# A two-layer decoder step on 8 cores: packed table transfers, scaled weights instead of scaled context, and a last tile in two halves

## What was changed

- The gains are joined to the first part of x; rope, q_rope, kv_gain, turn_sum and new_mask become one transfer (tables), ident, select, flags, state and bias another (fixed). The queue's order changes: the fifth convolution unit now stands before wuk, wuv and wukT.
- The tables land in scratch, the gathers of cache rows wait for tables_loaded, and the second gather also for tile kv3.
- The gain is multiplied into wkv (wkv_scaled) and no longer into each context block. ScalarE runs a Square before its data is there, and TensorE runs 22 products of ones first.
- The store of the tails has its own semaphore and buffer; the high and low splits around the o stage, at its boundary and at that of oc are put in another order.
- t1_1 is made by halves of its columns in two PSUM banks, the left half closing first; the last squares are scaled beforehand, and the left store of y is issued by ScalarE.

```diff
-        + feed("f1", 1) + ["t1_1"])
+        + feed("f1", 1) + ["t1_1", "t1_2"])
...
             for i in range(4):
-                two = slice(2 * i, 2 * i + 2)
-                sp.dma_start(x0[:, two, :], x[:, two, :]).then_inc(x_part_loaded[i], 16)
+                first, last = N_GAINS * (i > 0) + 2 * NT * i, N_GAINS + 2 * NT * (i + 1)
...
+            sp.dma_start(fixed[:], a["fixed"]).then_inc(fixed_loaded, 16)
             conv_unit(0)
             conv_unit(1)
+            sp.dma_start(scratch[:, 0:N_TABLES], a["tables"]).then_inc(tables_loaded, 16)
             sp.dma_start(wuq, rows3(a["wuq"], 3)).then_inc(wuq_loaded, 16)
-            sp.dma_start(ident[:], a["ident"]).then_inc(ident_loaded, 16)
-            sp.dma_start(state, rows3(a["state"], NCH)).then_inc(state_loaded, 16)
-            sp.dma_start(rope, a["rope"].rearrange("p (b s c) -> p b s c", b=4, s=2)).then_inc(att_loaded, 16)
...
-            for u in (2, 3):
+            sp.dma_start(mask, a["mask"]).then_inc(mask_loaded, 16)
+            for u in (2, 3, 4):
                 conv_unit(u)
             sp.dma_start(wuk.rearrange("p k m -> p (k m)"), a["wuk"]).then_inc(attw_loaded, 16)
...
-            for u in (4, 5):
-                conv_unit(u)
+            conv_unit(5)
...
-            pool.wait_ge(att_loaded, 16 * 8)
+            pool.wait_ge(tables_loaded, 16)
             gather_rows(0)
+
+            pool.wait_ge(tile_full, T["kv3"] + 1)
             pool.wait_ge(attw_loaded, 48)
             gather_rows(1)
...
+            pool.wait_ge(ss_ready, 8)
+            step(pool.tensor_tensor(n_ss(6), n_ss(6), n_ss(8), ALU.add))
+            step(pool.tensor_scalar(n_ss(6), n_ss(6), EPS, None, ALU.add))
             pool.wait_ge(ss_ready, 9)
-            step(pool.tensor_tensor(n_ss(6), n_ss(6), n_ss(8), ALU.add))
             step(pool.tensor_tensor(n_ss(6), n_ss(6), n_ss(9), ALU.add))
-            token_scale(6, 9)
+            step(pool.tensor_tensor(t_rstd(6), n_ss(6), exponent[:], ALU.pow), t_rstd_ready)
...
+            pe.wait_ge(ones_set, 1)
+            for i in range(WARM):
+                pe.matmul(bank("ct")[:, 0:P], ones[:], ones[:], start=True, stop=True)
...
-                pe.wait_ge(xc_ready, b + 1)
+                pe.wait_ge(xc_loaded[b], 16)
                 for k in range(KD):
-                    ins = mm(bank(t)[:, 0:KV], xc[:, b, k, :], wkv[:, k, :], k, KD)
+                    if b == 0 and k % 4 == 0:
+                        pe.wait_ge(wkv_ready, k // 4 + 1)
+                    ins = mm(bank(t)[:, 0:KV], xc[:, b, k, :], wkv_scaled[:, k, :], k, KD)
...
+                    if t == "t1_1":
+
+                        for half, name in enumerate(("t1_1", "t1_2")):
+                            some = slice(2 * P * half, 2 * P * half + 2 * P)
+                            if q == 0 and half:
+                                open_tile(name)
+                            for k in range(QUAD):
...
+                                pe.matmul(bank(name)[:, some], high[:, row, :], w_high[:, k, some], start=row == 0, stop=False)
+                                pe.matmul(bank(name)[:, some], high[:, row, :], w_low[:, k, some], start=False, stop=False)
+                                ins = pe.matmul(bank(name)[:, some], low[:, row, :], w_high[:, k, some], start=False, stop=last and k == 3)
+                            if last:
+                                close(name, ins)
...
+            act.wait_ge(spare_set, 1)
+            step(act.activation(spare[:, 0:1], spare[:, 1:2], ACT.Square))
...
-                        act.wait_ge(stored, 32)
+                        act.wait_ge(kv_stored, 16)
...
-            split_highs(3)
+            split_highs(4)
             act.wait_ge(y_whole, 1)
...
+            act.wait_ge(tails_stored, 16)
+            boundary(1, 5, 7)
...
             act.activation(h[:, 0:WIDE], by_token[0], ACT.Copy, scale=t_rstd(6)).then_inc(left_out_ready, 1)
+            act.wait_ge(left_out_ready, 1)
+            act.dma_start(a["y"][:, 0:WIDE], h[:, 0:WIDE]).then_inc(y_stored, 16)
...
+            def scale_weights(i):
+                some = slice(4 * i, 4 * i + 4)
+                dve.wait_ge(wkv_loaded[i], 16)
+                dve.tensor_tensor(wkv_scaled[:, some, :], wkv[:, some, :], across(gains_of(0)[:, some], KV), ALU.mult).then_inc(wkv_ready, 1)
...
-                dve.tensor_tensor(xc[:, b], xc[:, b], across(gains_of(0), P), ALU.mult).then_inc(xc_ready, 1)
...
-            split_lows(1)
-            x_split_low(0, 0, 4, Y[:, 0:4, :], 2)
             full("cc")
             step(dve.tensor_copy(n_scale, bank("cc")[:, 0:4]), free("cc"))
...
+            x_split_low(0, 0, 4, Y[:, 0:4, :], 2)
             outputs(3)
+            split_lows(1)
...
-            boundary(1, "o", None, 4)
+            boundary(1, "o", None, 3, (4, 6))
```

More of the change, by code:

```diff
@@ L89 @@
 SLOTS, HIGHS = 12, 5
+WARM = 22
 USED = {1: 1, 2: 0, 3: 1, 4: 1, 5: 0}
@@ L120 @@
 PLAN = plan_slots()
-G_V, G_Q, G_TAP, N_GAINS = 7, 64, 67, 79
+G_V, G_Q, G_TAP, N_GAINS = 7, 64, 67, 80
+N_FIXED = P + S + 2 + 2 * NS * NCH + GR
+N_TABLES = 4 * 2 * ROPE + P + R + P + NS * P
 def build(nc, a):
@@ L157, in build @@
         h = sb("h", [P, D])
-        full_room = sb("full_room", [P, 2 * D])
+        input_room = sb("input_room", [P, N_GAINS + 2 * D])
+        gains, full_room = input_room[:, 0:N_GAINS], input_room[:, N_GAINS:]
         x_room = sb("x_room", [P, 4 * D])
@@ L181, in build @@
         bank = lambda t: psum[:, T[t] % BANKS, :]
+        part = parts(fixed)
+        ident, select, flags = part(P), part(S), part(2)
+        state = rows3(part(2 * NS * NCH), NCH)
+        bias = part(GR)
         slots = [slot_room[:, UNIT * i:UNIT * (i + 1)] for i in range(SLOTS)]
         lows = [halved(f"low{i}", "slot_room", UNIT * i, UNIT) for i in range(SLOTS)]
-        highs = [halved(f"high{i}", "high_room", UNIT * i, UNIT) for i in range(4)] + [halved("high4", "full_room", 0, UNIT)]
+        highs = [halved(f"high{i}", "high_room", UNIT * i, UNIT) for i in range(4)] + [halved("high4", "input_room", N_GAINS, UNIT)]
         x_high = [halved(f"x_high{i}", "x_room", 2 * D * i, KD, P) for i in range(2)]
@@ L200, in build @@
         wuq = rows3(early(3 * D), 3)
+        wkv_scaled = rows3(hid_room[:, 4 * 4 * KV:4 * 4 * KV + KD * KV], KD)
         cqn = early(QR)
@@ L234, in build @@
         mask = part(KEYS)
-        tails = part(6 * NCH).rearrange("p (c i t) -> p c i t", c=NCH, i=3)
+        tails = sb("tails", [P, 6 * NCH])[:].rearrange("p (c i t) -> p c i t", c=NCH, i=3)
         part = parts(high_room[:, 3 * UNIT:4 * UNIT])
@@ L254, in build @@
         sample_y = part(NCH * NS * TD)
+        part = parts(scratch)
+        rope = part(4 * 2 * ROPE).rearrange("p (b s c) -> p b s c", b=4, s=2)
+        q_rope, kv_gain, turn_sum = part(P), part(R), part(P)
+        new_mask = rows3(part(NS * P), NS)
         line = scratch[0:1, 0:512]
@@ L275, in build @@
         t_rstd = lambda n: small[:, 80 + n:81 + n]
-        spare = small[:, 96:98]
+        spare = sb("spare", [P, 2])[:]
         conv_segments = lambda x: x.rearrange("p (s t) -> p s t", s=NS)
@@ L298, in build @@
         rows_loaded = [sem(f"rows_loaded{s}") for s in range(NS)]
-        stored = sem("stored")
+        kv_stored = sem("kv_stored")
+        tails_stored = sem("tails_stored")
         v_stored = sem("v_stored")
@@ L304, in build @@
         bank_free = [sem(f"bank_free{i}") for i in range(BANKS)]
+        ones_set = sem("ones_set")
+        spare_set = sem("spare_set")
         consts_set = sem("consts_set")
@@ L432, in unit @@
                 sp.dma_start(slots[slot], a["weights"][U_MAIN + i]).then_inc(w_loaded[slot], 16)
-            x, w = rows3(a["x"], KD), rows3(a["wkv"], KD)
+            w = rows3(a["wkv"], KD)
             contexts = a["xc"].rearrange("p (b k t) -> p b k t", b=NCTX, k=KD)
-            sp.dma_start(gains[:], a["gains"]).then_inc(gains_loaded, 16)
             for i in range(4):
-                two = slice(2 * i, 2 * i + 2)
-                sp.dma_start(x0[:, two, :], x[:, two, :]).then_inc(x_part_loaded[i], 16)
+                first, last = N_GAINS * (i > 0) + 2 * NT * i, N_GAINS + 2 * NT * (i + 1)
+                if i == 0:
+                    sp.dma_start(input_room[:, 0:last], a["x"][:, 0:last]).then_inc(x_part_loaded[0], 16)
+                else:
+                    sp.dma_start(input_room[:, first:last], a["x"][:, first:last]).then_inc(x_part_loaded[i], 16)
                 if i % 2 == 0:
@@ L489, in _ @@
             sp.wait_ge(y_stored, 16 * 2)
-            sp.wait_ge(stored, 16 * 2)
+            sp.wait_ge(kv_stored, 16)
+            sp.wait_ge(tails_stored, 16)
             sp.wait_ge(v_stored, 16 * NS)
@@ L495, in _ @@
             step, _ = stepper(pool, pool_step)
-            pool.memset(ones[:], 1.0).then_inc(consts_set, 1)
+            pool.memset(ones[:], 1.0).then_inc(ones_set, 1)
+            pool.memset(spare, 1.0).then_inc(spare_set, 1)
```

(67 more changed lines are left out.)

75 lines of the change are left out of this document (27 added, 48 removed).

## What the kernel has to compute

```python
for i in range(DEPTH):                        # DEPTH = 2
    a = _rms(h, norm_mix[i])
    if i % 2 == 0:                            # layer 0: short convolution + latent attention
        hc, gc, gb, cq, ckv, kpe = _split_last(a @ w_in, (512, 512, 512, 384, 256, 32))
        y_conv = gb * conv3(concat(conv_prev, gc * hc))
        ckv, kpe = _rms(ckv, kv_norm), _rope(kpe, cos, sin)
        q = (_rms(cq, q_norm) @ w_uq).reshape(b, t, 8, 96)
        # prompt: causal over 512 keys; sample: 2048 past keys, gathered by page, and 4 new ones
        y = concat(y_conv, attend(q, ckv, kpe)) @ w_out
    else:                                     # layer 1: gated mixing of positions
        z = gelu(a @ w_in)
        u, v = z[..., :1024], _rms(z[..., 1024:], v_norm)
        y = (u * (tril(w_s) @ v + b_s)) @ w_out
    h = h + y
    h = h + (maximum(_rms(h, norm_ffn[i]) @ w_ff1[i], 0) ** 2) @ w_ff2[i]
    h = h + sigmoid(_rms(h, norm_ple[i]) @ w_ple_gate[i]) * (p[i] @ w_ple[i])
y = _rms(h, norm_f)
```

## Where the time went without the edit

| | before |
|---|---|
| median time of 3 runs | 417.8 us |
| the profiled execution's own time | 419.49 us |
| its span, slowest core (core 3) | 417.3 us |
| spans of the other cores | 410.7 to 413.5 us |
| granted TensorE clock, core 3 | 0.972 |
| PE / DVE / ACT busy | 91% / 76% / 62% |
| DMA over the span | 117.81 MB, mean 282 GB/s |

### Profiler output for the unedited kernel

The page is one execution under the profiler, slowest core; times in us unless marked ns, Lnnn a source line. Parts: engine busy times, 40 slices in busy tenths (PEclk is TensorE's granted clock), DMA queues, the critical chain, the costliest instruction groups (busy, mean ns, idle before and its releaser), DMA issues.

```text
span 417.3 us, 5369 instructions; the slowest of 8 cores (410.7 to 417.3 us)
## 1 busy us (share of the span) xinstructions
PE 381.5 (91%) x2013; PEld 299.3 (72%) x2013; DVE 318.8 (76%) x368; ACT 258.9 (62%) x285; POOL 24.5 (6%) x39
## 2 busy tenths in 40 slices
PE   2699999999978899999999989999899999998991
PEld 1378995565757688888888867777678888886761
DVE  1555556467894999999988778879999999777752
ACT  0433013356524968988767587997788887666632
POOL 1002140000010003000000020200000000000011
PEclk9999999999996989999999999999999999999897
DMA  7999989044976899999999999999999999999101
GB/s 196 334 328 292 341 282 313 22 133 171 279 219 210 269 342 313 345 348 339 346 341 340 333 339 338 335 341 349 319 344 340 347 335 338 342 347 331 60 0 50
DMA packets 20169, 117.81 MB, mean 282 GB/s; under 512 B 2920, under 2 KB 4616, under 8 KB 7600
## 3 DMA queue, kind: packets, MB, share of 16 engines
q1 hardware_dynamic: 18880, 112.59, 80.9%
q0 software_dynamic: 1264, 4.89, 3.5%
HBM read 116.75 MB, written 0.72 MB: 281 GB/s over the span
## 4 chain that ended last, share of the span: by engine, by line
PE 60%; DVE 15%; DMA 13%; ACT 6%; issue 4%; SPq 1%; POOL 0%; DVEq 0%; ACTq 0%; POOLq 0%
PE psum L559 18%; PE psum L881 13%; PE psum L883 13%; PE psum L882 13%; DMA slot_room<-in_weights 10%; DVE low L1414 6%; ACT high L1083 4%; DMA full_room<-in_x 2%; PE psum L830 2%; DVE slot_room L1388 1%; DVE x_low L1511 1%; DVE high_room L1364 1%; DVE high_room L1370 1%; DVE hid_room L1604 1%; DVE ssum L1276 0%
## 5 line engine op out<-in xcount | busy, mean ns | idle before, releaser
L1414 DVE TENSOR_TENSOR low<-slot_room,high 128x2048 fp32r<-128x2048 f32 x88 | 200.6, 2300 | 17.7 <-ACT high L1083 13.6
L1083 ACT ACTIVATE high<-slot_room 128x2048 fp32r<-128x2048 f32 x88 | 167.6, 1915 | 43.9 <-DMA slot_room<-in_weights 21.6
L881 PE MATMUL psum<-high,x_high 128*128 128x512 f32 x224 | 93.4, 417 | 6.5 <-DVE x_low L1511 5.4
L883 PE MATMUL psum<-high,x_low 128*128 128x512 f32 x224 | 88.8, 396 | 0.0
L882 PE MATMUL psum<-low,x_high 128*128 128x512 f32 x224 | 88.5, 395 | 0.0
L881 PEld LDWEIGHTS psum<-high,x_high 128*128 128x128 f32 x224 | 42.8, 191 | 17.9 <-issue 9.1
L881 PE MATMUL psum<-high,hid_high 128*128 128x512 f32 x128 | 51.2, 400 | 0.0
L882 PE MATMUL psum<-low,hid_high 128*128 128x512 f32 x128 | 50.5, 395 | 0.0
L883 PE MATMUL psum<-high,hid_low 128*128 128x512 f32 x128 | 50.4, 393 | 0.0
L883 PEld LDWEIGHTS psum<-high,x_low 128*128 128x128 f32 x224 | 42.8, 191 | 9.6
L882 PEld LDWEIGHTS psum<-low,x_high 128*128 128x128 f32 x224 | 42.9, 192 | 8.0 <-issue 0.5
(11 more groups left out here) (226 smaller groups left out, 369.1 us busy)
## 6 DMA issues: line engine op xcount, KB each, us to landing
slot_room<-in_weights SPq DMA_DIRECT2D x96, 1024.0 KB, 20.4
slot_room<-in_xc SPq DMA_DIRECT2D x3, 512.0 KB, 9.7
slot_room<-in_wq SPq DMA_DIRECT2D x1, 1536.0 KB, 13.5
slot_room<-in_wuq SPq DMA_DIRECT2D x1, 1536.0 KB, 22.3
slot_room<-in_wkv SPq DMA_DIRECT2D x2, 576.0 KB, 7.6
full_room<-in_x SPq DMA_DIRECT2D x4, 132.0 KB, 6.9
slot_room<-in_wuk SPq DMA_DIRECT2D x1, 512.0 KB
slot_room<-in_wuv SPq DMA_DIRECT2D x1, 512.0 KB
```

Source lines behind the costliest of these rows:

```text
L881: pe.matmul(out, high[:, row, :], w_high[:, k, :], start=row == 0, stop=False)
L883: ins = pe.matmul(out, low[:, row, :], w_high[:, k, :], start=False, stop=last and k == 3)
L1083: act.activation(high_of(i)[:], unit_of(i), ACT.Copy).then_inc(high_ready, 1)
L1414: dve.tensor_tensor(low_of(i)[:], unit_of(i), high_of(i)[:].bitcast(F), ALU.subtract).then_inc(low_ready, 1)
```

## Measured

The kernel now needs 2.4% less time.

The kernel after takes 407.84 us (median of four runs, 406.81 to 408.47), 417.86 before on the same chip: a ratio of 0.9756 (95% interval 0.9731 to 0.9782), 10.0 us less. The forecast was 409.3 us, 405.5 to 413.5.

A forecast was written before the change was run, and what follows sets the result against it. The prediction took the slowest core to be bound by its weight stream. It summed 3.5 us (start), 3.5 us (handover) and 1.5 us (end) to 8.5 us, so 409.3 us, expecting 405.5 to 413.5.

The forecast's parts named there:

- The start: Before the first context tile: scaling the key/value weights as they land and loading the table ahead takes about 3.5 us off.
- The transfers: From the first context tile to 60 us: TensorE is fed without a gap that counts; rows gathered earlier only ease DMA.
- my strongest way to a slower kernel: Attention weights queue behind a convolution unit, keys stall TensorE, handover comes later, doubled end products eat their gain: 420 us; slower 0.04.
- The handover: ScalarE's 4.91 us store wait and the 2.29 us low half before the sample mix's scaling go: 3.5 of 7.2 us.
- The end: After the last product: left half closed early, two POOL steps off the path, left store on its own queue: about 1.5 us.
- That the weight stream bounds the slowest core: Slowest core, 300 to 350 us: DMA always busy at 340 GB/s, the chain of waits ending in a weight transfer.
- whatever makes the o stage start earlier to move the end by about as much: First layer's output projection: starting it earlier moves the whole weight stream, and the end with it, by about as much.
- the sum of 8.5 us: Whole kernel: 3.5 us at the start, 3.5 at the handover and 1.5 at the end, giving 409.3 us.
- its first term: Start of the kernel: about 3.5 us off the path before the first context tile.
- its last: End of the kernel, after the last product: about 1.5 us.

## Afterwards

### Why the prediction was right, and which steps of it missed

**Main cause.** The kernel is 10.0 us faster because TensorE reaches the first big weight stage about 10 us earlier (117.6 us for 127.4, median of the cores), and most of that lead is still there at the last product (6.6 us on the median core), where the tail is 0.8 us shorter. These 7.4 us are what the median core gains (its span fell by 7.5); the rest of the 10.0 is that the slowest core stands less far behind the others. With the old order of computing at the start (context scaled by VectorE, table loaded late, no products ahead) the kernel took 413.6 us, 5.7 more than with the change. With the old handover (ScalarE waiting for the store of the tails, a low half in front of the sample's weights) it took 411.1 us, 3.2 more. With the last tile whole it took 409.3 us, 1.4 more; this last one is the least certain, since its interval overlaps that of the change. These come to 10.3 us of a measured 10.0, but the agreement is partly luck. The whole tile in the new order of the tail is not the tail of before. And on the median core the first two put back delay the last product by 5.5 and 5.1 us, where the whole change moves it by 6.6: the parts do not simply add up.

**The start, right in kind, mis-sized.** I said that scaling the weights and loading the table ahead takes 3.5 us off. Putting the old order back cost 5.7 us. With it the first context tile started 4.0 us later (median of the cores), near the 3.5 forecast, and its 16 products took 5.84 us for 4.1 us, which the forecast left out. That second part is the clock. On the slowest core before, the tile came after 3.95 us without work and took 5.84 us; after, with TensorE working from 0.99 us on, it took 4.15 us on the slowest core at a granted clock of 1.00. With the scaling alone put back, TensorE of core 2 stood 2.80 us, the granted clock fell to 0.50, 1.2 GHz, and the same products took 7.21 us. It does not fall every time: in the kernel before, five of the eight cores ran the tile in 4.15 us after waits of 1.39 to 3.12 us. The Trainium skill says on its page TensorE: Matmul & The Clock Gate, under What's actually happening, that "the default state is throttled, and activity releases the throttle"; the traces agree: on core 0 after, the products of ones start 0.21 us apart up to 5.0 us and 0.11 us apart from 5.2 us on.

The late table load was 1.28 us on the path before and is off it after. The page ScalarE: Activation LUTs of the Trainium skill, under What ACT_TABLE_LOAD costs, gives about 1283 ns for the load; the trace agrees.

**The transfers, right at the start, a small share missed later.** I gave the packed tables no share of the path. With the old computing order and the packed transfers, the sums of squares came at 22.8 us, 22.1 before: they brought nothing at the start. Later they, or the new order of the queue, brought a little. Before, TensorE waited for the fifth convolution unit on three cores (2.39, 1.20 and 0.89 us on cores 0, 2 and 5); this is core 0:

```profile
60.19 3.36 PE L559 MATMUL psum<-x_room,slot_room 128*128 128x132 f32 x16 [2.39 <-DMA slot_room<-in_weights]
```

No core has this wait after the change, with the old start or the old handover either. From the first convolution tile (cv0) to the first product of the o stage the median core needs 89.9 us before, 89.2 with only the old handover put back, and 86.1 after, so about 0.7 us belongs here. No run put the old queue back alone, so this share is read from the traces and not shown by an experiment. That the attention weights now stand behind a convolution unit in the queue, my strongest way to a slower kernel, did not delay TensorE: the lead of 5.0 us at cv0 had grown to 9.8 us by the handover.

**The handover, right.** The handover is the step from the attention to the o stage, where ScalarE waited 4.91 us for the store of the tails and a low half of 2.29 us stood in VectorE's way. I forecast 3.5 us of these 7.2. Putting both back cost 3.2 us of the time, 2.8 us at the first product of o and 5.1 us at the last product of the median core.

**The end, too high.** For closing the left half of the last tile early and storing it on its own queue I forecast 1.5 us. The distance from the last product to the end fell from 8.9 to 8.1 us, 0.8 us. The left half does close early, but its square sits in ScalarE's program in front of the right half's sigmoid, which then starts 0.57 us after the products are done. With the whole tile in the new order of the tail the distance is 9.5 us, so the halves themselves bring about the 1.5 us, and the order takes part of it away.

**That the weight stream bounds the slowest core: wrong.** I took DMA busy all the time at 340 GB/s between 300 and 350 us as the sign of it. The same row has TensorE busy for 49.52 of these 50 us. The slots are refilled at the pace at which TensorE empties them, so a busy stream did not mean that anyone waited for it. On core 3, the slowest before, ScalarE did wait 21.6 us for weights, but this hardly reached TensorE, which from the first product of the o stage to the last was busy 271.18 of 280.83 us:

```profile
128.05:408.88 280.83, 271.18 (x1233) 216.86 (x1233) 239.49 (x197) 213.61 (x196) 11.56 (x10) 0.98 0.90 307
```

Core 7, where ScalarE waited 17.7 us, ended at 411.9 us, with the cores 1, 2, 5 and 6 that waited only 2.3 to 5.4 us in all (410.7 to 411.7 us); on cores 0 and 4 it was 6.7 and 14.0 us. So TensorE was the bound, with the stream close behind. How close, one run showed: with VectorE's old order of low halves at the two boundaries (after the o and the oc stage) TensorE was 2.5 us ahead at the second feed-forward, ScalarE waited 12.4 to 23.3 us for weights on every core, seven cores lost 1.9 to 4.4 us in one wait at the end of that feed-forward, and the time stayed at 407.5 us. A kernel that moves only half of each weight unit, which would show the room directly, gave no time, so how much room the stream leaves stays open.

**Not foreseen: what was given back.** I expected whatever makes the o stage start earlier to move the end by about as much. The lead of the median core was 9.8 us at the first product of o, 13.3 us at the end of that stage and 6.6 at the last product. The change also moved VectorE's low halves (the differences that it makes of the weight units) behind the boundaries, so that three of them (6.70 us) stand in front of the first square of a feed-forward: TensorE stood 2.0 to 4.2 us there in layer 0 and 2.1 us in layer 1. With the old order these waits are gone, but the lead is lost later, against the weight stream, and the time is the same. That the sum of 8.5 us came near 10.0 is partly luck: its first term was too small by 2.2 us and its last too large by 0.7, what is given back had no term, and neither had the 2.5 us by which the slowest core gains more than the median one.

**Open.** The time fell by 10.0 us, the median span of the eight cores in the profiled executions by 7.5 (411.8 to 404.25). The rest is on the slowest core, which was 5.5 us above the median before and 2.4 us after. It is not a matter of core 3: in fourteen other executions of the kernel before, the slowest was each of the cores 1 to 7 at least once. What makes one core fall behind in an execution is not shown.

### What to carry to other kernels

A stream that is busy all the time need not be the bound: look at whether its consumers wait, core by core, before a gain is counted from it. A wait at the start costs itself and, on some cores, the clock behind it, so count both when a wait is taken away. When two engines run neck and neck, a gain in front passes through only until the next one is caught, so follow the lead by milestones over the whole run and not only where the change acts.

### What the runs showed of the hardware

VectorE's square of 128x512 (both inputs in SBUF) took 2.83 us on core 0 while POOL's product of 128x1024 was running, and 0.68 us once that product was held back. The same 2.83 us came up on core 2 with the old handover put back, where the square started at 149.17 us and POOL's product ran from 148.95 for 2.50 us. On core 0 the square ended at 148.83 us, 0.55 us after POOL (145.34 + 2.94). So it looks like blocking and not like slower sharing: the square ended about as long after POOL as it takes alone. The Trainium skill, page SBUF — State Buffer, section SBUF: two separate sides, calls the shared port pair of these two engines "an exclusive lock, not a bandwidth split"; the traces agree.

256-column products with a weight load each started every 0.12 us at the end, 512-column products every 0.23 us: splitting the tile in two cost TensorE about 0.3 us (13.3 us from the start of the last turned tile to that of the last product, 13.0 with the tile whole).
